# The experts' weight stream: a ring of 16 slots instead of 8, loaded two slots at a time

### What is the reference?

```python
def expert_choice_ffn(h, w_router, w1, w3, w2):
    '''Expert-choice routing within each sample (routed set = this stream of one sample).
    Each expert picks its top-C tokens by softmax affinity, C = 2 * N / N_EXPERTS.'''
    B, N, D = h.shape
    cap = EC_CAPACITY_FACTOR * N // N_EXPERTS
    aff = jax.nn.softmax((h @ w_router).astype(jnp.float32), axis=-1)
    gate, idx = lax.top_k(jnp.swapaxes(aff, 1, 2), cap)
    bidx = jnp.arange(B)[:, None, None]
    xg = h[bidx, idx]
    a = jnp.einsum('becd,edf->becf', xg, w1)
    b = jnp.einsum('becd,edf->becf', xg, w3)
    ye = jnp.einsum('becf,efd->becd', jax.nn.silu(a) * b, w2) * gate[..., None].astype(h.dtype)
    return jnp.zeros_like(h).at[bidx, idx].add(ye)
...
def first_block(...):
    ...
        hx = modulate(rmsnorm(x, norm_mix_g[l]), ada_x[0], ada_x[1])
        yx, _ = token_mixer(hx, *mix_params, rows, GRID_W, ctx_state)
        x = x + ada_x[2][:, None, :] * yx
        hx2 = modulate(rmsnorm(x, norm_ffn_g[l]), ada_x[3], ada_x[4])
        x = x + ada_x[5][:, None, :] * expert_choice_ffn(hx2, w_router[l], w_exp1[l], w_exp3[l], w_exp2[l])
    return rmsnorm(x, final_norm_g)

def swiglu(u, w1, w3, w2):
    return (jax.nn.silu(u @ w1) * (u @ w3)) @ w2
...
def second_block(...):
    cos, sin = rope_tables(x.shape[1])
    h = x
    for l in range(DEPTH_2):
        h = h + 0.5 * swiglu(rms_norm(h, ffn1_norm[l]), ffn1_w1[l], ffn1_w3[l], ffn1_w2[l])
        h = h + token_mixer_2(rms_norm(h, mix_norm[l]), w_in[l], b_gate[l], attn_sink[l], pool_w[l],
                            pool_scale[l], w_branch_attn[l], w_branch_pool[l], w_out[l], cos, sin)
        h = h + 0.5 * swiglu(rms_norm(h, ffn2_norm[l]), ffn2_w1[l], ffn2_w3[l], ffn2_w2[l])
    return rms_norm(h, final_norm)
```

### What does the change do?

The stream is laid out and loaded in pairs: one DMA moves two neighbouring slots, 16 KB for each partition, and raises `pair_loaded`. A second ring of 8 slots, `ring_b`, lies on memory that the prologue uses for its tables, spectra and Hyena and mLSTM operands. The sync engine fills it first once `z_done` says that the Hyena branch is through, then goes on in turns over both rings for the 384 slots of the experts, and over the first ring alone for the layers. In the layers that memory holds `w_hi`, the `u` and `hid` areas and the attention scores. What must live beside `ring_b` was moved: the router's and the experts' operands, four Hyena columns, parts of the scan. The loop over the experts has two of them in its body, since 24 slots are one and a half turns of 16. The mask for the selection comes from the identity and is no longer loaded; two clearings come later in the program.

```diff
+PAIRS = RING // 2
+LAYERS_AT = FIRST_SLOTS + NE * EXPERT_SLOTS
+FIRST_TURNS = FIRST_SLOTS // RING
+LAYER_TURNS = FIRST_TURNS + NE * EXPERT_SLOTS // (2 * RING)
+EXTRA = RING * SLOT
...
-        WIDE = 21590
-
-
-        with nc.sbuf_tensor("wide", [P, WIDE], F32) as wide:
+
+
+        with ExitStack() as first:
+            def early(name, n, dt=F32):
+                return first.enter_context(nc.sbuf_tensor(name, [P, n], dt))
+
+            tables = early("tables", N_TABS)
+            spectra = early("spectra", ORDERS * 2 * TT * HYC)
+            hy_a = early("hy_a", 8 * T)
+            k_area = early("k_area", H * 2 * T)
+            q_area = early("q_area", H * T)
+            tail = early("tail", EXTRA - N_TABS - 4 * TT * HYC - 8 * T - 3 * H * T)
+        with nc.sbuf_tensor("ring_b", [P, RING, SLOT], F32) as ring_b:
             pass
-        tabs2 = sb("tabs2", [P, N_TABS2])
-        LATER = WIDE - N_TABS2
-        with nc.sbuf_tensor("later", [P, LATER], F32) as later:
+        with nc.sbuf_tensor("w_hi", [P, SPLITS, SLOT], F32R) as w_hi:
             pass
-        w_hi = sb("w_hi", [P, SPLITS, SLOT], F32R)
+        w_area = sb("w_area", [P, SPLITS * SLOT])
         u_hi = sb("u_hi", [P, KD, T], F32R)
         u_lo = sb("u_lo", [P, KD, T], F32R)
-        HELD = SPLITS * SLOT + 2 * KD * T
         with nc.sbuf_tensor("hid_area", [P, 8 * T], F32) as hid_area:
             pass
         hid_hi = sb("hid_hi", [P, 4, T], F32R)
         hid_lo = sb("hid_lo", [P, 4, T], F32R)
-        mixer_area = sb("mixer_area", [P, LATER - HELD - 8 * T])
+        with nc.sbuf_tensor("att_r", [P, 4096], F32R) as att_r:
+            pass
+        att_area = sb("att_area", [P, 4096])
+
+        with nc.sbuf_tensor("scan_area", [P, 4368], F32) as scan_area:
+            pass
+        tabs2 = sb("tabs2", [P, N_TABS2])
+        with nc.sbuf_tensor("expert_area", [P, 2560], F32) as expert_area:
+            pass
+        mixer_area = sb("mixer_area", [P, 2560])
...
-            for s in range(RING):
-                sp.dma_start(ring[:, s, :], d["stream"][s]).then_inc(sig(f"slot_loaded{s}"), 16)
-            with sp.Fori(1, N_SLOTS // RING) as rev:
-                for s in range(RING):
-
-                    sp.wait_ge(sig("slot_used"), rev * RING + (s + 1 - RING))
-                    sp.dma_start(ring[:, s, :], d["stream"][rev * RING + s]).then_inc(sig(f"slot_loaded{s}"), 16)
+
+            def load(pair, n):
+                half = (ring, ring_b)[pair // PAIRS]
+                s = pair % PAIRS * 2
+                sp.dma_start(half[:, s:s + 2, :].rearrange("p s n -> p (s n)"),
+                             d["stream"][n]).then_inc(sig(f"pair_loaded{pair}"), 16)
+
+            for i in range(PAIRS):
+                load(i, i)
+            with sp.Fori(1, FIRST_SLOTS // RING) as rev:
+                for i in range(PAIRS):
+
+                    sp.wait_ge(sig("slot_used"), rev * RING + (2 * i + 2 - RING))
+                    load(i, rev * PAIRS + i)
+
+            sp.wait_ge(sig("z_done"), ORDERS)
+            for j in range(2 * PAIRS):
+                if j >= PAIRS:
+                    sp.wait_ge(sig("slot_used"), FIRST_SLOTS - RING + 2 * (j - PAIRS) + 2)
+                load((j + PAIRS) % (2 * PAIRS), FIRST_SLOTS // 2 + j)
+            with sp.Fori(1, NE * EXPERT_SLOTS // (2 * RING)) as rev:
+                for j in range(2 * PAIRS):
+                    sp.wait_ge(sig("slot_used"), rev * (2 * RING) + (FIRST_SLOTS - 2 * RING + 2 * j + 2))
+                    load((j + PAIRS) % (2 * PAIRS), rev * (2 * PAIRS) + (FIRST_SLOTS // 2 + j))
+            with sp.Fori(0, LAYERS * LAYER_SLOTS // RING) as rev:
+                for i in range(PAIRS):
+                    sp.wait_ge(sig("slot_used"), rev * RING + (LAYERS_AT - RING + 2 * i + 2))
+                    load(i, rev * PAIRS + (LAYERS_AT // 2 + i))
...
-            act.dma_start(bmask, d["bmask"]).then_inc(sig("bmask_loaded"), 16)
...
-                    turn = l * (LAYER_SLOTS // RING) + (first + n) // RING
-                    act.wait_ge(sig(f"slot_loaded{n % RING}"), turn * 16 + 16)
+                    turn = l * (LAYER_SLOTS // RING) + (LAYER_TURNS + n // RING)
+                    act.wait_ge(sig(f"pair_loaded{n % RING // 2}"), turn * 16 + 16)
                     if n >= SPLITS:
 
-                        act.wait_ge(sig("slot_used"), l * LAYER_SLOTS + first + n + 1 - SPLITS)
+                        act.wait_ge(sig("slot_used"), l * LAYER_SLOTS + (LAYERS_AT + n + 1 - SPLITS))
...
-            V.memset(v_tok[:, :, :, P:], 1.0).then_inc(sig("cleared"), 1)
+            V.memset(silu_c[:, :, :], 0.0).then_inc(sig("cleared"), 1)
...
+            V.memset(v_tok[:, :, :, P:], 1.0)
...
-            V.memset(zeros, 0.0)
...
+            V.memset(zeros, 0.0)
...
-            dve.wait_ge(sig("bmask_loaded"), 16)
-            V.tensor_tensor(bdiag[0:NE], bmask[0:NE], topf[0:NE, :].unsqueeze(1).broadcast_to([NE, NE, CAP]), ALU.mult)
+            V.tensor_tensor(bdiag[0:NE], ident[0:NE, 0:NE].unsqueeze(2).broadcast_to([NE, NE, CAP]),
+                            topf[0:NE, :].unsqueeze(1).broadcast_to([NE, NE, CAP]), ALU.mult)
...
-                pe.wait_ge(sig(f"slot_loaded{n % RING}"), (turns + n // RING) * 16 + 16)
+                pe.wait_ge(sig(f"pair_loaded{n % RING // 2}"), (turns + n // RING) * 16 + 16)
                 return ring[:, n % RING, :]
+
+            def expert_slot(two, n):
+
+                at = (n + RING) % (2 * RING)
+                turn = two * (2 * EXPERT_SLOTS // (2 * RING)) + (n // (2 * RING) + (FIRST_TURNS if at < RING else 0))
+                pe.wait_ge(sig(f"pair_loaded{at // 2}"), turn * 16 + 16)
+                return (ring, ring_b)[at // RING][:, at % RING, :]
...
-            turns0 = FIRST_SLOTS // RING
-            with pe.Fori(0, NE) as e:
-                turns = e * (EXPERT_SLOTS // RING) + turns0
-
+            def expert(two, half):
+                e = two * 2 + half
+                at = half * EXPERT_SLOTS
...
-                        w = slot(i * KD + k, turns)
+                        w = expert_slot(two, at + i * KD + k)
...
-                    w = slot(2 * KD + i, turns)
+                    w = expert_slot(two, at + 2 * KD + i)
...
+            with pe.Fori(0, NE // 2) as two:
+                for half in range(2):
+                    expert(two, half)
...
-            turns1 = (FIRST_SLOTS + NE * EXPERT_SLOTS) // RING
+            turns1 = LAYER_TURNS
...
-    out = {"stream": np.concatenate(stream)}
-    assert out["stream"].shape == (N_SLOTS, P, SLOT), out["stream"].shape
+    slots = np.concatenate(stream)
+    assert slots.shape == (N_SLOTS, P, SLOT), slots.shape
+    out = {"stream": paired(slots)}
```

More of the change, by code:

```diff
@@ L141, in build @@
         area_n = sb("area_n", [P, 4096])
-        with nc.sbuf_tensor("area_hr", [P, 4096], F32R) as area_hr:
-            pass
         area_h = sb("area_h", [P, 4096])
@@ L197, in build @@
         g_in, g_forget = gates[:, 0::2, :], gates[:, 1::2, :]
-        r = Region(wide, 0, WIDE)
+        hm = area_n[:, 2048:3072].rearrange("p (t h e) -> p t h e", t=TT, h=H)
+        r = Region(tables, 0, N_TABS)
         dft = r.take(2, TT, T)
@@ L201, in build @@
         causal = r.take(2, 384)
[L202 to L211, removed]
+        spec = spectra[:, :].rearrange("p (o j t c) -> p o j t c", o=ORDERS, j=2, t=TT)
+        pm = (pm0, k_area[:, :].rearrange("p (j t c) -> p j t c", j=2, t=TT))
+        kT = k_area[:, :].rearrange("p (h t) -> p h t", h=H)
+        qT = q_area[:, :].rearrange("p (h t) -> p h t", h=H)
+        yspec = pm[1]
+        r = Region(q_area, 0, H * T)
         hid1 = r.take(T)
@@ L215, in build @@
         turns = r.take(T)
-        r = Region(wide, base, WIDE)
-        raw = r.take(4, 2 * T)
+        filt = tail[:, 0:N_FILT]
+        r = Region(tail, 0, 2 * TT * H * VW)
+        v_tok = r.take(2 * TT, H, VW)
+        z_tok = tail[:, 0:TT * HYC].rearrange("p (t c) -> p t c", t=TT)
+        raw_at = r.at
+        raw = tail[:, raw_at:raw_at + 2048].rearrange("p (c t) -> p c t", c=4)
+        yt = tail[:, raw_at:raw_at + 2048].rearrange("p (c t) -> p c t", c=4)
+        r = Region(tail, raw_at, raw_at + 2048)
+        ee = r.take(2, TT, T)
+        inter = r.take(TT, 2 * VW)
+        den = r.take(TT, 2)
+        hsq = tail[:, raw_at:raw_at + 1024].rearrange("p (h e) -> p h e", h=TT * H)
+        r = Region(scan_area, 0, 4368)
+        hy_b = r.take(4, T)
+        oT = r.take(H, T)
         mrow = r.take(2, T)
@@ L221, in build, with hy @@
         states = r.take(2 * H, VW)
-        hm = r.take(TT, H, P)
+        def hy(c):
+            return hy_a[:, c * T:(c + 1) * T] if c < 8 else hy_b[:, c - 8, :]
         r = Region(lcols, 0, N_LCOLS)
@@ L225, in build @@
         mcols = r.take(8)
[L226 to L230, removed]
         hstat = stat[:, 0:2, :].rearrange("p a b -> p (a b)")
[L232 to L235, removed]
+        r = Region(area_h, 0, 3072)
         grow = r.take(D)
```

(59 more changed lines are left out.)

### What does the profiler show before the change?

The page is one execution under the profiler, slowest core; times in us unless marked ns, Lnnn a source line. Parts: engine busy times, 40 slices in busy tenths (PEclk is TensorE's granted clock), DMA queues, the critical chain, the costliest instruction groups (busy, mean ns, idle before and its releaser), DMA issues.

```text
span 2497.3 us, 31333 instructions
## 1 busy us (share of the span) xinstructions
PE 2158.2 (86%) x12642; PEld 1440.0 (58%) x12642; DVE 823.1 (33%) x1079; ACT 597.7 (24%) x715; POOL 0.2 (0%) x4
## 2 busy tenths in 40 slices
PE   7999898777777777777777799998999999999998
PEld 2477674222222222222222699897999899888998
DVE  3422533000000000000000555556555555556554
ACT  2311101000000000000000433463433433463333
POOL 0000000000000000000000000000000000000000
PEclk9999998988788878888878899999999999999999
DMA  8336433999999999999999555433455455433552
GB/s 341 114 119 231 172 118 127 409 422 422 422 422 422 422 422 422 422 422 422 422 422 421 224 185 186 167 134 139 169 186 186 175 186 186 169 119 135 186 187 92
DMA packets 91395, 658.49 MB, mean 264 GB/s; under 512 B 10144, under 2 KB 10528, under 8 KB 11808
## 3 DMA queue, kind: packets, MB, share of 16 engines
q1 hardware_dynamic: 88992, 647.01, 65.8%
q10 hardware_dynamic: 2304, 10.05, 1.1%
HBM read 655.97 MB, written 1.05 MB: 263 GB/s over the span
## 4 chain that ended last, share of the span: by engine, by line
PE 62%; DMA 27%; DVE 5%; ACT 3%; issue 2%; SPq 0%; ACTq 0%; DVEq 0%
PE ps L1101 61%; DMA ring<-stream_dram 26%; PE ps L1110 1%; ACT w_hi L499 1%; ACT later L477 1%; DVE later L924 0%; DVE area_h L1020 0%; DVE mixer_area L1024 0%; DMA wide<-filt_dram 0%; DVE later L918 0%; DVE later L914 0%; DVE wide L788 0%; ACT area_h L567 0%; DVE wide L795 0%; DVE area_n L622 0%
## 5 line engine op out<-in xcount | busy, mean ns | idle before, releaser
L1101 PE MATMUL ps<-ring,later 128*32 128x512 f32 x3072 | 581.8, 750 | 208.4 <-DMA ring<-stream_dram 177.1
L1101 PEld LDWEIGHTS ps<-ring,later 128*32 128x32 f32 x3072 | 112.7, 124 | 648.0 <-DMA ring<-stream_dram 448.5
L954 DVE TENSOR_TENSOR ring_lo<-ring,w_hi 128x2048 fp32r<-128x2048 f32 x174 | 398.7, 2292 | 246.4 <-ACT w_hi L499 245.7
L1101 PE MATMUL ps<-u_hi,w_hi 128*128 128x256 f32 x1664 | 474.4, 285 | 2.9 <-DVE u_lo L961 2.9
L1101 PE MATMUL ps<-u_lo,w_hi 128*128 128x256 f32 x1664 | 473.0, 284 | 0.0
L1101 PE MATMUL ps<-u_hi,ring_lo 128*128 128x256 f32 x1664 | 472.1, 284 | 0.0
L499 ACT CAST w_hi<-ring 128x2048 fp32r<-128x2048 f32 x174 | 331.1, 1904 | 219.9 <-PE ps L1101 219.8
L1101 PEld LDWEIGHTS ps<-u_hi,w_hi 128*128 128x128 f32 x1664 | 318.8, 192 | 7.8 <-DVE u_lo L961 5.6
L1101 PEld LDWEIGHTS ps<-u_lo,w_hi 128*128 128x128 f32 x1664 | 317.6, 191 | 1.7
L1101 PEld LDWEIGHTS ps<-u_hi,ring_lo 128*128 128x128 f32 x1664 | 318.2, 191 | 0.0
L477 ACT COPY later<-ps 128x1024 f32<-128x1024 f32 x16 | 16.2, 1012 | 636.6 <-PE ps L1101 636.6
(11 more groups left out here) (245 smaller groups left out, 1816.9 us busy)
## 6 DMA issues: line engine op xcount, KB each, us to landing
ring<-stream_dram SPq DMA_DIRECT2D x616, 1024.0 KB, 14.6
wide<-filt_dram ACTq DMA_DIRECT2D x1, 1728.0 KB, 7.5
wide<-tabs_dram ACTq DMA_DIRECT2D x1, 1408.0 KB, 10.4
tabs<-tabs_dram ACTq DMA_DIRECT2D x1, 1296.0 KB, 5.8
x_tok<-x_dram ACTq DMA_DIRECT2D x1, 1024.0 KB, 14.6
area_n<-ctx_dram ACTq DMA_DIRECT2D x1, 1024.0 KB, 19.1
fin_rows<-fin_rows_dram ACTq DMA_DIRECT2D x2, 512.0 KB, 4.2
out_dram<-x_tok SPq DMA_DIRECT2D x2, 512.0 KB, 2.6
```

Of the source, the lines that this page charges most:

```text
L954: V.tensor_tensor(ring_lo[:, n % RING, :], ring[:, n % RING, :], w_hi[:, n % SPLITS, :].bitcast(F32), ALU.subtract).then_inc(sig("w_ready" ...
L1101: ins = M.matmul(out, lhsT, rhs, start=start, stop=stop, **more)
```

### What were the times without the change?

| | before |
|---|---|
| median of 3 runs | 2496.18 us (2495.41 to 2497.45) |
| the profiled execution, its time | 2499.19 us |
| its span in the profile | 2497.3 us |
| PE (tensor engine) busy | 2158.2 us, 86% |
| DVE (vector engine) busy | 823.1 us, 33% |
| ACT (scalar engine) busy | 597.7 us, 24% |
| chain that ended last | PE 62%, DMA 27%, DVE 5%, ACT 3% |
| DMA of the stream | 616 issues, 1024 KB each, 14.6 us from issue to landing |
| moved over the span | 658.49 MB, mean 264 GB/s |

### Faster or slower?

The edit saved 1.3% of the run time.

The kernel after the change takes 2462.97 us (median of 4 runs, 2459.99 to 2465.26), beside 2496.72 us before on the same chip: a ratio of 0.9868, 95% interval 0.9857 to 0.9880.

What follows compares the result with a forecast made beforehand. The prediction took the weight stream to bound the experts' stage, at DMA share 1.01 and 421 GB/s. Its sum was 2496.2 - 19.9 + 3.0 = 2479.3 us, range 2466 to 2486.

Steps and rivals of the forecast that it cites:

- The step that failed: In the experts' stage, 16 KB rows instead of 8 KB leave little to win with queues at share 1.01; no gain counted.
- Eight slots fewer to wait for: At the experts' start, eight more slots already on the chip: waits for 368 slots instead of 376, 19.9 us less.
- costs of the pair: In the experts' stage, queues restart after two slots used, +1.1 us; last two slots worked off after landing together, +1.9 us.
- No loss in the layers: In the two layers, eight slots in four pairs should do at DMA share 0.46; gain not given back.
- The way to slower: In the experts' stage, 16 KB rows stream 3% slower over 368 slots: +28 us, near 2507 us; chance of slower 0.05.

### Why was the prediction wrong: the longer rows were taken to be worth nothing?

**The main cause.** The experts' stage is bound by the weight stream, before and after. The change shortened it, from the first product with a slot to the last copy, from 942.5 to 910.8 us, by two gains. The second ring lets 16 slots instead of 8 be on the chip when the first expert starts; with everything of the change but the long rows the stage took 925.4 us, 17.1 less. The rows of 16 KB instead of 8 KB raise the stream's rate from 422 to 428 GB/s; that took the stage from 925.4 to 910.8 us, 14.6 less. The prediction had the first gain, 16.9 us, to a few tenths of a microsecond, in part by luck, and put the second at nothing.

**The step that failed** was: the row of a pair is 16 KB instead of 8 KB, but queues that are busy all the time leave little to win by it. The share of 1.01 says that the engines are always occupied, not that they move bytes all the time. An engine takes 310.7 ns for a row of 8 KB (131,072 bytes of 16 engines at 421.85 GB/s) and 611.8 ns for one of 16 KB (262,144 bytes at 428.5 GB/s). The difference, 301.1 ns, is what 8 KB cost; 9.6 ns are left over for each row. Half as many rows save 4 x 9.6 = 38 ns a slot on each engine, and over 368 slots 14 us, which is the missing term. With rows of 4 KB and nothing else changed an engine took 160.0 ns a row, half of 301.1 plus 9.5, and the stage 953.2 us, 42.3 more than with 16 KB; the kernel took 2508.88 us. What in a row costs the 9.6 ns isn't shown. With the second ring, one DMA for a pair and rows of 8 KB the stream kept the 422 GB/s of before, and so it did with half rows taken out of the paired layout. So it is not the deeper ring, the number of DMAs or the place in DRAM that makes the rate.

The 301.1 ns are 435 GB/s over 16 engines. The Trainium skill, in "DMA: Bandwidth & Descriptors", section "Where 436 GB/s comes from", puts the ceiling of the ports into the on-chip memory at 435.2 GB/s; the runs agree, once the price of a row is taken out. Against that figure the 422 GB/s of before left 3%, which the profile's full share hid.

**Eight slots fewer to wait for: right.** 8 x 2.48 = 19.9 us, less the costs of the pair, made 16.9 us in the prediction, and the kernel with the second ring but two loads of one slot, in rows of 8 KB, for each pair has a stage shorter by 16.9 us than before (17.1 with one load for a pair). The free time ahead of the experts sufficed: from 341 to 415 us the queues moved 297 GB/s instead of 173, 9.2 MB more, and after that they were idle again (share 0.04) until the experts started. With the long rows but the second ring left empty at the start, the kernel took 2482.56 us, and the stage 18.7 us more than with it filled, where the rate of 428 GB/s would make 19.6. That both the gain and the costs of the pair came out somewhat smaller than put is why their difference agrees so closely: that part is luck.

**The costs of the pair: about right.** The loads start again 3.2 us after the first product (437.09 - 433.89), before 1.7 (436.60 - 434.86): 1.5 more, where 1.1 was put. Behind the last landing the tensor engine works 2.9 us instead of 1.9: 1.0 more, where 1.9 was put, as each slot of a pair was taken to cost the 1.91 us that a single one took. These 2.92 us fell at a granted clock of 0.64; the pair that landed before it took 1.94 us for both slots, at 1.00. Together 2.5 us against 3.0.

**No loss in the layers: right.** No wait of the tensor engine for the ring shows there after the change either, at a DMA share of 0.45.

**The way to slower** was that rows of 16 KB stream at a lower rate. They stream at a higher one.

**What the prediction did not see** is that the second ring is also what makes the pairs pay. With the pairs put into the old ring of eight, and nothing else of the change, the kernel took 2493.32 us, ratio 0.9989 to before, hardly distinct from it, where 2485 had been forecast. Between two experts no slot of the ring is used, and behind the expert's last pair only eight slots of stream, 19.6 us, can be asked for before the next expert's first pair has been used. The pause lasted 9.4 to 9.5 us nine times, and the stream held; it lasted 11.0 to 11.7 us six times, with a granted clock of 0.75 to 0.80 instead of 0.98 to 1.00, and each time the queues ran dry (in one case 147 GB/s over 3 us). Over 920 us of the stage that cost 9.0 us of stream. With the same rows and eight slots at the start, but 16 in the later turns, the stream held 428 GB/s through such pauses, and the stage was 9.4 us shorter. The kernel with the old ring also keeps the old areas, but the 9.0 us leave little for them.

**What stays open.** Outside the experts' stage the profiled execution after is 5.7 us shorter than the one before. Kernels with all of the new code outside the stage differ by up to 7.8 us from each other there (1546.2 to 1554.0 us), so whether the moved areas gave anything isn't shown. In the kernel before, with single slots, no pause was longer than 9.9 us, so how a ring of eight single slots stands a pause of 11 us was not measured: what the dry queues owe to the size of a load and what to the clock is not separated.

### What carries over to other kernels?

A stage whose queues are busy all the time can still be made faster: look at the bytes of one packet, and compare the rate with the rate at another row length, before calling the bytes the bound. Lay weights out so that a partition's row is as long as the buffers allow, and check the ring's depth, in time, against the longest stretch in which no buffer comes free, at the lowest clock that the profile shows there. Buffers that lie on memory of an earlier stage give a gain once, what the stream takes to fill them, if the queues are idle ahead of the bound stage.

### What did the runs show of the hardware?

- An engine's time for a row was 160.0 ns for 4 KB, 310.7 ns for 8 KB and 611.8 ns for 16 KB: about 9.6 ns a row and 301.1 ns for each 8 KB. That the price still counts at 8 KB, 3% of the row, was not expected.
- The DMA share stood at 1.03, 1.01 and 1.01 while the rate was 410, 422 and 428 GB/s: a full share didn't tell them apart.
- The same adding and gathering between two experts took 9.4 to 9.5 us at a granted clock of 0.98 to 1.00 and 11.0 to 11.7 us at 0.75 to 0.80, and only the longer ones emptied the ring of eight slots.
- Twice the DMAs at the same rows, each with its small packets (5148 instead of 2574 in 800 us), changed neither the rate, 422 GB/s, nor the length of the stage, 925.6 beside 925.4 us.
- One core's stream from DRAM held 428 GB/s over 800 us.
